# Attention tiles of 64 queries by 192 keys, weighted sums by pairs of units, and attention spread over q and a gate pass

**Profile.** One profiled execution on the slowest core, in us unless ns is written; L12 is line 12 of the kernel. 1 busy time (PEld: TensorE's weight loads), 2 busy tenths in 40 slices (PEclk: granted clock), 3 DMA queues, 4 the chain that ended last, 5 costly groups with the idle time before them and its releaser, 6 DMA issues.

```text
span 1578.5 us, 25146 instructions; the slowest of 8 cores (1525.2 to 1578.5 us)
## 1 busy us (share of the span) xinstructions
PE 1224.8 (78%) x7632; PEld 653.5 (41%) x7632; DVE 768.5 (49%) x1775; ACT 591.0 (37%) x1573; POOL 102.8 (7%) x196
## 2 busy tenths in 40 slices
PE   0096477699799949948779969995976668959997
PEld 0063233255356514524335526652443334525553
DVE  0035465433566414556653356651435566346645
ACT  2323234321655531324442164562033344245632
POOL 0000000000010000000000001000000000000100
PEclk9998789799899979979889989997988799989999
DMA  9857978757599474986466567649299347675754
GB/s 171 144 103 127 95 117 112 93 102 134 94 154 160 87 154 60 217 135 117 75 89 101 91 107 121 105 90 147 41 208 157 71 74 131 122 133 86 127 113 113
DMA packets 142305, 184.71 MB, mean 117 GB/s; under 512 B 108704, under 2 KB 111776, under 8 KB 138144
## 3 DMA queue, kind: packets, MB, share of 16 engines
q0 software_dynamic: 29440, 126.50, 49.2%
q1 hardware_dynamic: 110576, 48.74, 17.2%
q10 hardware_dynamic: 2160, 7.87, 1.8%
HBM read 273.89 MB, written 13.89 MB: 182 GB/s over the span
## 4 chain that ended last, share of the span: by engine, by line
PE 55%; DMA 21%; DVE 11%; ACT 7%; issue 5%; SPq 1%; DVEq 0%; ACTq 0%; POOLq 0%
PE ps L452 45%; DMA PT<-P 8%; PE ps L777 6%; DMA hT<-xn 5%; ACT xn L895 3%; DVE sn L1202 3%; DMA xl<-xin 3%; DVE smx L1216 2%; DMA ring<-wcv_t 2%; DVE P L1235 2%; DMA x<-xin 1%; ACT junk L813 1%; SPq L1521 1%; PE ps L675 1%; ACT xn L825 1%
## 5 line engine op out<-in xcount | busy, mean ns | idle before, releaser
L452 PE MATMUL ps<-hT,ring 128*128 128x512 bf16 (+2 forms) x4512 | 777.2, 332 | 110.5 <-ACT hT L839 53.1
L452 PEld LDWEIGHTS ps<-hT,ring 128*128 128x128 bf16 x4512 | 421.7, 101 | 439.1 <-issue 188.2
L777 PE MATMUL ps<-ring,arena 128*128 128x512 bf16 x748 | 166.6, 385 | 45.0 <-DVE tmp L1133 41.8
L895 ACT ACTIVATE xn<-sn,smx 128x257 bf16<-128x257 f32 (+1 forms) x256 | 125.6, 494 | 170.4 <-DVE smx L1219 170.4
L452 PE MATMUL ps<-arena,ring 128*128 128x512 bf16 (+2 forms) x768 | 134.9, 319 | 0.7 <-DVE M L1313 0.7
L777 PEld LDWEIGHTS ps<-ring,arena 128*128 128x128 bf16 x748 | 73.8, 99 | 136.7 <-issue 52.4
L1379 DVE SCALAR_TENSOR_TENSOR C_sb<-uext,vecB_sb,C_sb 128x512 f32<-128x512 bf16 (+1 forms) x110 | 70.9, 645 | 101.1 <-ACT C_sb L994 100.7
L985 ACT ACTIVATE uext<-ps 128x512 bf16<-128x512 f32 (+1 forms) x110 | 56.4, 513 | 134.2 <-PE ps L452 134.2
L919 ACT ACTIVATE ge<-ps 128x512 bf16<-128x512 f32 x96 | 44.8, 470 | 152.9 <-PE ps L452 127.0
L452 PEld LDWEIGHTS ps<-arena,ring 128*128 128x128 bf16 x768 | 71.0, 99 | 50.9 <-issue 4.1
L1092 DVE TENSOR_SCALAR hT<-hT,modT 128x256 bf16<-128x256 bf16 x96 | 26.0, 342 | 134.0 <-DMA hT<-xn 133.8
(11 more groups left out here) (116 smaller groups left out, 969.6 us busy)
## 6 DMA issues: line engine op xcount, KB each, us to landing
ring<-wup_t POOLq DMA_DIRECT2D x66, 512.0 KB, 7.2
ring<-wg_t POOLq DMA_DIRECT2D x48, 512.0 KB, 6.4
ring<-wcv_t POOLq DMA_DIRECT2D x24, 768.0 KB, 13.3
ring<-wdn_t POOLq DMA_DIRECT2D x12, 896.0 KB, 8.6
y<-x SPq DMA_DIRECT2D x17, 512.0 KB, 9.8
ring<-wadaT_t POOLq DMA_DIRECT2D x8, 1024.0 KB, 13.4
ring<-wq_t POOLq DMA_DIRECT2D x6, 1024.0 KB, 10.8
ring<-wmix_t POOLq DMA_DIRECT2D x6, 1024.0 KB, 9.7
```

The source lines that it names most:

```text
L452: ins = e.matmul(ps[:, b, 0:n], lhsT=lhs(kc), rhs=rhs(kc), start=(kc == 0), stop=(kc == 7))
L777: ins = e.matmul(ps[:, tt, 0:512], lhsT=AR[:, jf, tt * 128:(tt + 1) * 128], rhs=wv[:, jf - a, :], start=(jf == 0), stop=(jf == NJF - 1))
L895: ins = e.activation(out=ex[slot][:, i, lo:hi], in_=sn[slot][:, i, lo:hi], func=AF.Exp, scale=slope_of(head_of(unit[2], unit[3], i)) if un ...
```

**Timings so far.**

| | us | share |
|---|---|---|
| median of three runs | 1567.19 | |
| the profiled execution | 1580.09 | |
| its span (slowest core) | 1578.5 | |
| TensorE busy | 1224.8 | 78% |
| VectorE busy | 768.5 | 49% |
| ScalarE busy | 591.0 | 37% |
| TensorE in the chain that ended last | | 55% |
| DMA in that chain | | 21% |

**Reference program.**

```python
h = _rmsnorm(x, norm1_g) * (1.0 + sc1) + sh1
proj = h @ w_in
b_gate, c_gate, xa, q, k, v, ga, gb = jnp.split(proj, cuts, axis=-1)
u = c_gate * xa
uc, new_conv = _causal_conv(u, conv_buf, conv_w)
ya = (b_gate * uc) @ w_conv_out
o, k_state, v_state = attend(q, k, v, attn_sinks.reshape(N_KV_HEADS, GROUP))
yb = o @ w_attn_out
mixed = jax.nn.sigmoid(ga) * ya + jax.nn.sigmoid(gb) * yb
x = x + g1 * (mixed @ w_mix_out)
h2 = _rmsnorm(x, norm2_g) * (1.0 + sc2) + sh2
a, val = jnp.split(h2 @ w_up, 2, axis=-1)
ac, new_ffn = _causal_conv(a, ffn_buf, ffn_conv_w)
x = x + g2 * ((jax.nn.gelu(ac, approximate=False) * val) @ w_down)
```

```python
s = jnp.einsum('...qhgd,...khd->...hgqk', q, k).astype(jnp.float32) * (HEAD_DIM ** -0.5)
s = s - _alibi_slopes()[:, :, None, None] * dist[..., None, None, :, :]
s = jnp.where(valid[..., None, None, :, :], s, NEG_INF)
m = jnp.maximum(jnp.max(s, axis=-1, keepdims=True), sink)
p = jnp.exp(s - m)
p = p / (jnp.sum(p, axis=-1, keepdims=True) + jnp.exp(sink - m))
return jnp.einsum('...hgqk,...khd->...qhgd', p.astype(v.dtype), v)
```

**Change tried.**

- A unit of attention has two blocks (`ab`) of 64 queries by 192 keys for each pair of heads; the two heads of a pair stand in the upper and lower 64 rows of the scores. A unit's four rows of scores are 192 long and no longer 256. The first block of the sequence is masked by the bias and not shortened.
- Bias, maxima and their scaling are one step of VectorE (`S`), and the four exponentials one step of ScalarE (`E`); they stood in steps `S`, `R`, `E` and `F` spread over several projections.
- Weighted sums are formed for a pair of units at a time, `LAG` = 4 slots after the second one's scores; P has three buffers. Units go by key half `c` first.
- The second half of q moves from the q stage to the start of the middle stage; the second gate's projection moves there as a pass `gb` at its end, with its tanh kept in AR. Slots are spread over all of the stage (before: 0.9 of it). The gate stage keeps the attention output's projection (`wyb`).
- The v projections go between k and q, by groups.
- The up projection begins with four units of the first group (before two), with four `uext` buffers.
- In the down stage VectorE modulates the next chunk's first tile pairs after the residuals of the first half (before: ahead of all).
- ScalarE's queue issues the stores of y, the later loads of x and the cache copies, which SyncE's queue issued.

```diff
 def order_mid(ci):
-    base = []
+    base = [(("q", j, gi), 8 * sizes[gi]) for gi in range(2) for j in range(4, 8)]
...
     for j, gi in steps:
         base.append((("g1", j, gi), 16 * sizes[gi]))
+    for j, gi in steps:
+        base.append((("gb", j, gi), 8 * sizes[gi]))
...
-    span = MID_SHARE * total / (len(units) + 3)
+    span = total / (len(units) + LAG)
...
-            if slot >= 3 and UNITS[units[slot - 3]][0] == "p":
-                out.append(("PV", units[slot - 3]))
+            if slot >= LAG and UNITS[units[slot - LAG]][0] == "p" and UNITS[units[slot - LAG]][3] == 1:
+                out.append(("PV", units[slot - LAG]))
...
-                pend += [[1, ("R", g)], [2, ("E", g)], [3, ("F", g)]]
+                pend.append(("E", units[slot]))
...
             def scores(ci, g):
-                    for m2 in range(2):
-                        for half in range(2):
-                            ins = e.matmul(ps[:, half, m2 * 256 + lo:m2 * 256 + 256],
-                                           lhsT=AR[half * 64:(half + 1) * 64, 4 * c + 2 * u + m2, qs:qs + 128],
-                                           rhs=kT[half * 64:(half + 1) * 64, c, qs + lo:qs + 256], start=True, stop=True)
+                    for ab in range(2):
+                        for m2 in range(2):
+                            for half in range(2):
+                                ins = e.matmul(ps[m2 * 64:(m2 + 1) * 64, half, ab * 192:(ab + 1) * 192],
+                                               lhsT=AR[half * 64:(half + 1) * 64, 4 * c + 2 * u + m2, qs + ab * 64:qs + ab * 64 + 64],
+                                               rhs=kT[half * 64:(half + 1) * 64, c, qs + ab * 64:qs + ab * 64 + 192], start=True, stop=True)
...
             def weighted(ci, g):
+                for half in range(2):
+                    ins = e.matmul(outs[half][:, 0], lhsT=vsb[low, qb + 1, cols[half]], rhs=weights_of(half, low, 1), start=True, stop=False)
+                ins.then_inc(S["pe_low"], tick("pe_low", g))
+                for half in range(2):
+                    e.matmul(outs[half][:, 0], lhsT=vsb[full, qb, cols[half]], rhs=weights_of(half, full, 0), start=False, stop=True)
+                    e.matmul(outs[half][:, 1], lhsT=vsb[full, qb + 1, cols[half]], rhs=weights_of(half, full, 2), start=True, stop=False)
+
+                e.wait_ge(S["pe_low"], at("pe_low", g))
+                for half in range(2):
+                    ins = e.matmul(outs[half][:, 1], lhsT=vsb[high, qb, cols[half]], rhs=weights_of(half, high, 1), start=False, stop=True)
...
             def biased(ci, g):
-                for part in range(2):
-                    in0 = ps[:, part, 0:2 * width].rearrange("p (m k) -> p m k", m=2)[:, :, lo:hi]
-                    ins = e.tensor_tensor(out=sn[slot][:, 2 * part:2 * part + 2, lo:hi], in0=in0,
-                                          in1=bias[:, lo:hi].unsqueeze(1).to_broadcast([128, 2, hi - lo]), op=ALU.add)
-                ins.then_inc(S["dve_M"], tick("dve_M", g))
+                e.tensor_tensor(out=sn[slot][:, :, 0:n].rearrange("p (b m) k -> p b m k", b=2),
+                                in0=ps[:, 0:2, 0:2 * n].rearrange("p b (m k) -> p b m k", m=2), in1=bias, op=ALU.add).then_inc(
+                    S["dve_M"], tick("dve_M", g))
                 e.wait_ge(S["dve_M"], at("dve_M", g))
-                e.tensor_reduce(out=smx[:, slot, 0, :], in_=sn[slot][:, :, lo:hi], axis=AX.X, op=ALU.max, negate=True).then_inc(
+                e.tensor_reduce(out=smx[:, slot, 0, :], in_=sn[slot][:, :, 0:n + 1], axis=AX.X, op=ALU.max, negate=True).then_inc(
                     S["dve_nm"], tick("dve_nm", g, 0))
...
             def down_stage(ci):
-                    if mods:
-                        for pi in mods:
-                            modulate(1, ci + 1, pi)
-                        mods = []
                     e.wait_ge(S["pe_dn"], at("pe_dn", ci, h, p, tt))
                     resid(tt, 1, ci, tt, h, "dve_dt", "dve_dn", (ci, h, tt))
+                    if ci < LAST and h == 0 and tt == ntiles(ci) - 1:
+                        modulate(1, ci + 1, 0)
+                        modulate(1, ci + 1, 1)
+                    if ci < LAST and h == 1 and tt == 1:
+                        modulate(1, ci + 1, 2)
...
 def order_ffn():
-    return [(0, 0), (1, 0), (0, 1), (1, 1)] + [(jf, gi) for jf in range(2, NJF) for gi in range(2)]
+    return [(jf, 0) for jf in range(NUE)] + [(jf, 1) for jf in range(NUE)] + [(jf, gi) for jf in range(NUE, NJF) for gi in range(2)]
```

More of the change, by code:

```diff
@@ L41, with head_of @@
 MASKED = -1e30
-def head_of(c, u, e):
-    return 4 * (2 * c + e // 2) + 2 * u + e % 2
+LAG = 4
+def head_of(c, u, half, m2):
+    return 4 * (2 * c + half) + 2 * u + m2
 def slope_of(h):
@@ L79, in order_qk @@
     units = []
-    for block in ([("q", j) for j in range(4)], [("q", j) for j in range(4, 8)], [("k", c) for c in range(2)]):
-        for gi in range(2):
-            units += [b + (gi,) for b in block]
+    for gi in range(2):
+        units += [("k", c, gi) for c in range(2)] + [("q", j, gi) for j in range(4)]
+        units += [("v", tt, gi) for tt in group_tiles(ci, gi)]
     out = []
@@ L86, in order_qk @@
         out.append(u)
-        if ci > 0 and i % 2 == 1 and fins:
+        if ci > 0 and i % 3 == 1 and fins:
             out.append(fins.pop(0))
@@ L96, in units_of @@
     nqb = ntiles(ci) - 1 if ci == LAST else ntiles(ci)
-    prompt = [("p", qb, c, u) for qb in range(nqb) for c in range(2) for u in range(2)]
+    prompt = [("p", qb, c, u) for c in range(2) for qb in range(nqb) for u in range(2)]
     if ci == LAST:
@@ L156, in order_mid @@
         done += w
[L157 to L161, removed]
+        out += pend
+        pend = []
+    assert slot == len(units) + LAG and not pend
     return out
-MID_SHARE = 0.9
 def order_tail(ci):
@@ L170, in order_tail, with two_before @@
     out = [("mix", tt) for tt in range(n)]
-    out += [("up", 0, 0), ("up", 1, 0), ("M", 2), ("up", 0, 1), ("up", 1, 1)]
-    for jf in range(2, NJF):
-        out += [("up", jf, 0), ("up", jf, 1)]
+    out += [("up",) + unit for unit in FFN_UNITS[:3]] + [("M", 2)] + [("up",) + unit for unit in FFN_UNITS[3:]]
     return out
+NUE = 4
 def order_ffn():
-    return [(0, 0), (1, 0), (0, 1), (1, 1)] + [(jf, gi) for jf in range(2, NJF) for gi in range(2)]
+    return [(jf, 0) for jf in range(NUE)] + [(jf, 1) for jf in range(NUE)] + [(jf, gi) for jf in range(NUE, NJF) for gi in range(2)]
 FFN_UNITS = order_ffn()
+FFN_NO = {u: i for i, u in enumerate(FFN_UNITS)}
 FFN_BANK = {u: (2 * i) % 8 for i, u in enumerate(FFN_UNITS)}
+def two_before(jf, gi):
+    no = FFN_NO[jf, gi]
+    return FFN_UNITS[no - 2] if no >= 2 else None
 def order_down(ci):
@@ L210, in load_list @@
                 out.append(("wg1", ci, item[1]))
+            if item[0] == "gb" and item[2] == 0 and item[1] % 2 == 0:
+                out.append(("wgb", ci, item[1] // 2))
             if item[0] in ("adaT", "adaG"):
                 out.append(item)
[L213 to L216, removed]
+        for j in range(4):
+            out.append(("wyb", ci, j))
+            if ci == 0 and j in (1, 2):
+                out.append(("adaG", j + 1))
         out += [("wmix", ci, 0), ("wmix", ci, 1)]
@@ L378, in build @@
         vc = [xl[i].bitcast(BF16).rearrange("p (s d) -> p s d", d=256) for i in range(2)]
-        bd = [junk[:, 0:512], junk[:, 512:1024], ge[0][:], ge[1][:]]
-        ex = [xn[i][:, 0:1032].rearrange("p (e k) -> p e k", e=4) for i in range(2)]
-        qscale, slope_rows = att[:, 17:25], att[:, 25:26]
+        bd = [AR[:, 8 + 4 * hk:12 + 4 * hk, 640:768] for hk in range(4)]
+        ex = [xn[i][:, 0:776].rearrange("p (e k) -> p e k", e=4) for i in range(2)]
+        tmp_b = tmp.bitcast(BF16)
+        P = [tmp_b[:, 0:768], tmp_b[:, 768:1536], P2[:]]
+        qscale, slopes, slope_rows = att[:, 9:17], att[:, 17:25], att[:, 25:26]
         Dmask = Ds[:, 136:152]
@@ L524, in kwin @@
                 unload(("wk", LAST), "pe_kwin")
[L526 to L540, removed]
             def scores(ci, g):
@@ new lines, in weighted, with weights_of @@
+                for unit in (g - 1, g):
+                    name, key = moved_sem(unit)
+                    e.wait_ge(S[name], at(name, *key))
+                pt = PT[PAIR_NO[g] % 3]
+                outs = [ps[half * 64:(half + 1) * 64, 4, :].rearrange("p (u m a q) -> p a u m q", u=2, m=2, a=2) for half in range(2)]
+                cols = [slice((2 * c + half) * 64, (2 * c + half + 1) * 64) for half in range(2)]
+                def weights_of(half, rows, chunk):
+                    return pt[rows, :, 3 * half + chunk, :].rearrange("p u (m q) -> p u m q", m=2)
@@ L694, in mid_stage @@
                         held[b0 + 1] = [("dve_t1", (ci, j, gi))]
+                    elif kind_ == "gb":
+                        j, gi = item[1:]
+                        g0, n, kind = groups[gi]
```

(79 more changed lines are left out.)

507 lines of the change are left out of this document (234 added, 273 removed).

**Estimate beforehand.** The prediction took a VectorE-ScalarE loop in each chunk's attention stretch as the bound. It summed 90 us there, 35 in the down projection and about 10 elsewhere: 1567 - 135 = 1432 us; it predicted 1435, range 1375 to 1495.

**Outcome.** The kernel now needs 3.3% less time.

The changed kernel took 1515.38 us (median of 4 runs, 1506.38 to 1526.12) against 1568.06 us before: a ratio of 0.9674, with a 95% interval from 0.9578 to 0.9771. That is 53 us less, where 135 were forecast, and outside the range of 1375 to 1495.

What follows compares the result with a forecast made beforehand.

Steps and rivals of the forecast that it cites:

- 135 were forecast: Whole kernel: 90 us from the attention stretches, 35 from the down projection, about 10 from FFN opening and y stores.
- The bound: Attention stretch of each chunk: a loop through VectorE and ScalarE, about 6.7 us a slot, sets its length; neither engine is full.
- the 90 forecast: Attention stretches: about 30 us saved per chunk, old 180 plus 33 being 213 against a new 182.
- the larger of 160 and 159 us: New attention stretch per chunk: 160 us for the loop's 28 slots, or 126 + 33 = 159 us for TensorE.
- friction: New attention stretch: an unitemised allowance that brings loop and TensorE together to about 182 us.
- the three windows: Attention stretches of the three chunks before the change, 200, 180 and 180 us; VectorE said to be busy 56 to 61%.
- The step that failed: Attention stretch: four-unit lag and third P buffer take away most waits for transposes, counted inside the 30 us per chunk.
- about 1.0 us less of a slot: Attention loop: keys per tile fall from 256 to 192, streamed part scaled by three quarters, 6.7 to 5.6-5.8 us a slot.
- 35 us from no longer modulating ahead of the residuals: Down projection: 41.8 us of TensorE waiting for tmp, of which 35 are taken as saved.
- 10 for the opening of the FFN with the moved stores: Outside attention: longer FFN opening by first groups and y stores off the transposes' queue give about 10 us.
- The strongest way to the other side: Attention: smaller score matmuls and evacuations queue behind exponentials, slots stay 7.7 us, stretches 216 us, about 1590 us; slower, chance 0.03.

**Why the prediction was wrong, and where it was right.**

The main cause of the outcome is that the DMAs that transpose P (the attention weights) and the large weight loads ran into each other, and for stretches of some 20 us and more both all but stopped; such a stretch is called a jam below. With the transposes replaced by plain moves of the same bytes the changed kernel took 1435 us and not 1515, and the kernel before 1548 and not 1567. So 80 us of the changed kernel hang on the way P is moved, against 19 before, and the change brought 113 us with plain moves and 53 with transposes. With the transposes kept, two edits that only loosen the meeting gave back 53 us (weight loads cut in halves) and 48 us (one transpose in flight at a time). Of the 80 us some 50 are so shown to be the meeting. The other 30 can be the rest of it, or the engine time of the transposes themselves: the plain moves went in packets of 1536 bytes and not of 256, and no run separates these.

- *The bound.* The prediction said that a loop of bias, maxima, exponentials and normalising set the attention stretch, at 6.7 us a slot (one unit's turn), and that no engine was full. With plain moves in both kernels the stretches from q to the gate shrank from 290, 266 and 245 us to 262, 247 and 214, that is by 28, 19 and 31, 78 in all, near the 90 forecast. In the kernel before, plain moves took TensorE's wait for transposed weights on the slowest core from 72 to 12 us and the time by only 19, so something else did hold its stretch. The runs agree with the bound, but didn't isolate the loop from the spreading. The sum of the stretch was not all worked out: the larger of 160 and 159 us was raised to 182 by a "friction" of 22 that nothing backs, and VectorE's share in the three windows is 54 to 61%, not 56 to 61.
- *The step that failed.* "The lag of four units and the third P buffer take away most waits for transposes, which I count inside this." It took the transposes' time as given and the lag as enough. The waits weren't taken away. In the median of the eight cores TensorE waited 40 us for transposed weights, 54 before; VectorE's wait for a P buffer to be transposed grew from 30 to 43 us and TensorE's for the conv weights from 7 to 17. On the slowest core these were 53, 56 and 30 us (72, 40 and 7 before), where a transpose packet that took 30 ns before took 171 ns over 100 us. With plain moves all three were gone on the slowest core. The median stretches went from 302, 278 and 249 us to 287, 278 and 226: 38 us in place of 90, and hardly any of it on the slowest core in chunk 0 (313 before, 311 after). The term left out was the transfers' hold on each other.
- *It is the meeting of the two, not the transposes or the loads.* Cutting the loads of the conv and ada weights in two gave 1462 us; issuing each transpose only when the last had landed gave 1467 us. Each alone brings back 48 to 53 of the 80 us, and neither changes the bytes. The Trainium skill ("DMA: Bandwidth & Descriptors", "Queues, rings and completion order") says that each DMA engine goes round the queues that have work and drains a whole packet, typically 9 to 17 descriptors, from one before it turns to the next. By that rule small transfers wait for large ones at each turn, and shorter rows of the loads can shorten the wait; the run with loads in halves agrees in its direction (1462 us against 1515). Why the standstill is so deep, a DMA share over 1.2 at 43 to 66 GB/s, no run here shows.
- *What in the change brings it about* isn't settled. At most two transposes in flight as before (1515 us), the new row of 6 blocks in the kernel before (1563 us) and the y stores back on their old queue (1509 us) are not it alone; beginning attention after the second half of q gave 1498 us, a fifth of the 80 if the difference holds. What the records show is that transposes queued behind another beside large packets were 119 of 512, against 43 before. With at most two in flight the time in jams fell from 155 to 83 us without a gain, as VectorE waited in TensorE's place.
- *The size of a unit.* Forecast was about 1.0 us less of a slot; the operations fell from 5.7 to 5.1 us. Bias and maxima shrank about as forecast (1366 to 953 and 1218 to 957 ns), but an exponential took 539 ns for 193 columns where it took 501 for 257, its scale being now a column of a tile and no longer a constant. With 24 units the 0.4 us short of the forecast make, by estimate, some 9 us a chunk. The Trainium skill ("ScalarE: Activation LUTs", "What ACT_TABLE_LOAD costs") adds about 93 ns for each operand that is a column of a tile, and 0.833 ns a column. The estimate by these figures is 501 - 53 + 93 = 541 ns, and the trace agrees with 539.
- *Down and up projections.* Forecast was 35 us from no longer modulating ahead of the residuals, and 10 for the opening of the FFN with the moved stores. The down stages fell from 79 and 73 to 59 and 62 us, 31 in all, the up stages by 10. Both came out near their size; no run undid the order in the down stage or the opening of the FFN, and the moved stores, put back, cost nothing that shows (1509 us against 1515). On the slowest core part of the first was given back: 30 us of waiting for the down weights, 3 before. That wait doesn't hang on P's transposes alone, since it stood at 28 us on the slowest core with plain moves too, and no experiment was made on it.
- *The slowest core.* The metric is the slowest of eight cores, and the jams fall unevenly: in the four executions of the changed kernel the slowest was core 4, 0, 0 and 1. In the profiled executions the change made the fastest core 105 us faster (1525 to 1420) and the slowest 58 (1578 to 1520). The cores of the changed kernel lay 66 to 100 us apart, with plain moves 23 to 46. Of what plain moves gained, 60 us show in the median core as well (1476 to 1416 in the profiled executions); the rest is this spread.
- *The strongest way to the other side*, slots of 7.7 us with queued evacuations, didn't come. TensorE's waits for ScalarE's evacuations grew, but only from 7 to 26 us in all on the slowest core. Its 1590 us don't follow from its own numbers either: stretches of 216 us in place of 213 with nothing gained elsewhere make some 1576.

**What to carry to other kernels.**

Before transfers are counted as hidden by a longer lag, look at the DMA share beside the GB/s of their stretch: a share near or over 1 at half the usual GB/s says that they hold each other up, and one core that is far faster than the rest at the same program says how much there is to win. Where many small transposing packets share the engines with rows of 6 KB and more, try cutting the rows or keeping one transpose in flight; either won about 50 us here, more than any undone part of the schedule. A plain move in place of a transposing one tests more than the transposing: look at its packets too. Write the sum for the slowest core, not for the median.

**What the runs showed of the hardware that was not expected.**

- A transposing DMA of 192 KB landed in about 5 us with no large packet beside it and in 26 us in the median when it was queued behind another beside weight loads. The weight loads beside it stalled too: a packet of 6144 bytes, which takes 474 ns with nothing of SyncE's queue beside it, took over 4 us on average in the worst 3-us interval on seven of the eight cores, in the kernel before on one, and at most 1.6 us with plain moves. The Trainium skill ("Advanced Engine Details and Errata", "X-Bar Transpose (TRN2)") says that transposing DMAs are as fast as regular ones. Here, on the slowest core, the median landing was 6.2 us against 4.7 and the longest 51.3 against 13.5 us, so beside weight loads they differ, and the runs decide.
- One more wait in SyncE's program, which keeps transposes from queueing, made the kernel 48 us faster.
- A transposing DMA went in packets of 256 bytes at 28 ns each when undisturbed; a plain DMA of the same tile in packets of 1536 bytes at 68 ns, so it kept the DMA engines busy for less than half the time (by estimate 35 us in all against 90).
